# A depthwise convolution on TensorE in eight phases instead of four, sums of squares added by pairs, and another order of the opening

### What is the reference?

```python
y = rms_norm(h, mix_norm_g)
z = y @ w_in + b_in                               # 2048 columns: value, gate, u, v of 512 each
a = value * sigmoid(gate)
a = causal_dwconv(a, conv_a_w, conv_a_b)          # width 31, depthwise, 512 channels
A = silu(layer_norm(a))
v = layer_norm(gelu(v))                           # per 128-frame block, per head of 64 channels:
Bm = gelu(u) * (tril(w_spatial) @ v + b_spatial)
h = h + concat([A, Bm]) @ w_out
y2 = rms_norm(h, ffn_norm_g)
g, v = split(causal_dwconv(y2 @ w_up, conv_f_w))  # width 3, 2 x 2816 columns
h = h + (silu(g) * v) @ w_down
out = rms_norm(h, final_norm_g)
```

### What was edited?

The convolution has 16 channels x 8 phases on the partitions and 5 shifts of 64 positions. Its weight matrices are five units of 32 matrices each and no longer four of 36, so one channel chunk reads from two units. The shuffles have 8 transfers and not 4. The squares of sq1 (from tile 3 on), sq2 (from tile 2 on) and six of the eight of sq3 go as float32 into the buffers of the feed-forward pairs; GpSimd adds them by pairs into bf16, and TensorE sums 4, 4 and 5 blocks instead of 8. In the opening the constants are transferred after the first weight unit, the convolution weights are built later, and the norm of tile 2 stands after the layer norm of tile 1. VectorE issues the statistics of several blocks ahead of their aggregations.

```diff
-SLOT_EL = 4608
+SLOT_EL = 4096
-NPH = 4
-NSH = 9
+NPH = 8
+NCH = 128 // NPH
+NSH = 5
+HC = NSH - 1
...
     if s == "C":
-        return U_CV + item[2]
+        return (U_CV + item[2], U_CV + item[2] + 1)
...
 def make_plan(nt):
...
-    p += [("sq1", 1, range(8)), ("st1", 1), ("r1", 1), ("y1", 1, range(8)), ("cw", 1, 0), ("cw", 1, 1)]
+    p += [("sq1", 1, range(8)), ("st1", 1), ("r1", 1), ("y1", 1, range(8))]
...
-        p += [("cw", 1, 2), ("cw", 1, 3)] if c == 0 else []
+            p += [("cw", 1, 0), ("cw", 1, 1)] if (c, m) == (0, 1) else [("cw", 1, 2), ("cw", 1, 3)][m:m + 1] + [("cw", 1, 4)] * m if c == 2 else []
...
-    p += [("sq1", 2, range(8)), ("st1", 2), ("r1", 2)] if nt >= 2 else []
     p += [("ylc", 1, range(4)), ("ME", 1), ("lna", 1), ("ylc", 0, range(4)), ("ME", 0), ("ra", 1)]
-    p += [("lnb", 1, range(4)), ("sil", 1), ("lna", 0), ("ra", 0), ("lnb", 0, range(4)), ("sil", 0)]
-    p += [("hcp", 2), ("y1", 2, range(8))] if nt >= 2 else []
-    for m in (1, 0):
-        for k in range(KD):
-            p += [("O", m, k), ("xa", m, k)]
+    p += [("lnb", 1, range(4)), ("sil", 1)]
+    p += [("sq1", 2, range(8))] if nt >= 2 else []
+    for k in range(4):
+        p += [("O", 1, k), ("xa", 1, k)]
+    p += [("st1", 2)] if nt >= 2 else []
+    p += [("lna", 0), ("ra", 0), ("lnb", 0, range(4))]
+    p += [("r1", 2), ("hcp", 2), ("y1", 2, range(8))] if nt >= 2 else []
+    p += [("sil", 0)]
+    for k in range(4, KD):
+        p += [("O", 1, k), ("xa", 1, k)]
+    for k in range(KD):
+        p += [("O", 0, k), ("xa", 0, k)]
...
+def paired(s, m):
+
+    return s == "sq3" or (s == "sq2" and m > 1) or (s == "sq1" and m > 2)
...
 (TensorE)
-                    e.wait_ge(ready, n)
-                    o = bank(b0, *((rd, n) if m > 0 else (d_y1, 8) if s == "st1" else (d_yh, 1)))
-                    for k in range(KD):
-                        i = e.matmul(o[:, 0:W], onesm[:], src[:, k, 0:W], start=k == 0, stop=k == KD - 1)
+                    rows = range(KD)
+                    if paired("sq" + s[2], m):
+                        rows = (0, 1, 2, 6, 7) if s == "st3" else range(4)
+                        e.wait_ge(p_sq, pair_no["sq" + s[2], m, 2 if s == "st3" else 3] + 1)
...
+                    for k in rows:
+                        i = e.matmul(o[:, 0:W], onesm[:], src[:, k, 0:W], start=k == 0, stop=k == rows[-1])
...
 (ScalarE)
+            def square(s, m, k, in_):
+
+                n = pair_no[s, m, k // 2]
+                if k % 2 == 0:
+                    e.wait_ge(p_g, NFC * {"sq1": m - 2, "sq2": m - 1, "sq3": m}[s])
+                    if n >= NSET:
+                        e.wait_ge(p_sq, n - NSET + 1)
+                i = e.activation(out=acc[n % NSET][:, k % 2, :], in_=in_, func=AF.Square)
+                if k % 2 == 1:
+                    i.then_inc(a_qp, 1)
...
-                    for q in range(4):
-                        e.dma_start(out=aph[:, q, :, :], in_=a[32 * q:32 * q + 32, :, :, :]).then_inc(s_ain, 16)
+                    for q in range(NPH):
+                        e.dma_start(out=aph[:, q, :, :], in_=a[NCH * q:NCH * q + NCH, :, :, :]).then_inc(s_ain, 16)
...
 (VectorE)
-                    b = it[2]
-                    e.wait_ge(a_gv, n_v(m, b))
-                    mine(e.bn_stats(out=bst[:, b, :], in_=vt_of(m)[:, b, :]))
-                    own_done()
-                    e.bn_aggr(out=(bagh if m == 0 else bag)[:, b, :], in_=bst[:, b, :]).then_inc(d_bag, 1)
+                    for b in it[2]:
+                        e.wait_ge(a_gv, n_v(m, b))
+                        mine(e.bn_stats(out=bst[:, b, :], in_=vt_of(m)[:, b, :]))
+                    for i, b in enumerate(it[2]):
+                        e.wait_ge(d_own, own[0] - len(it[2]) + 1 + i)
+                        e.bn_aggr(out=(bagh if m == 0 else bag)[:, b, :], in_=bst[:, b, :]).then_inc(d_bag, 1)
...
 (GpSimd)
+                    for k in ks:
+                        if k % 2 == 0 and (s, m, k // 2) in pair_no:
+                            n = pair_no[s, m, k // 2]
+                            e.wait_ge(a_qp, n + 1)
+                            e.tensor_tensor(out=(mx if s == "sq3" else sq)[:, k // 2, :], in0=acc[n % NSET][:, 0, :],
+                                            in1=acc[n % NSET][:, 1, :], op=ALU.add).then_inc(p_sq, 1)
...
 (SyncE, opening)
             load_x(1)
+            e.wait_ge(wc[0], cast_val[0])
             e.dma_start(out=consts, in_=consts_d).then_inc(cst2, 16)
```

More of the change, by code:

```diff
@@ L45 @@
 NV = C_EPSL + 1
-K_WS, K_CA, K_SM, K_TR, K_BS = 0, 1024, 1600, 1728, 1856
-NCONST = 2368
-U_OUT, U_UP, U_DN, U_CV, NUNIT = 4, 6, 17, 25, 29
+K_WS, K_CA, K_SM, K_TR, K_BS = 0, 1024, 2304, 2432, 2560
+NCONST = 3072
+U_OUT, U_UP, U_DN, U_CV, NUNIT = 4, 6, 17, 25, 30
 def unit_el(u):
-    return 4096 if u < U_DN else 11 * 256 if u < U_CV else 4 * NSH * 128
+    return 4096 if u < U_DN else 11 * 256 if u < U_CV else 32 * 128
 def source(u, m):
@@ L67, in kept_at, with units_of @@
     return 2 if u >= U_DN else 1
-def unit_of(item):
+def units_of(item):
     s = item[0]
     if s in ("G", "V"):
-        return item[2] // 2
+        return (item[2] // 2,)
     if s == "B":
-        return 2
+        return (2,)
     if s == "U":
-        return 3
+        return (3,)
     if s == "O":
-        return U_OUT + item[2] // 4
+        return (U_OUT + item[2] // 4,)
     if s == "up":
-        return U_UP + item[2] // 2
+        return (U_UP + item[2] // 2,)
     if s == "dn":
-        return U_DN + 2 * item[2] + item[3]
+        return (U_DN + 2 * item[2] + item[3],)
     if s == "C":
-        return U_CV + item[2]
-    return None
+        return (U_CV + item[2], U_CV + item[2] + 1)
+    return ()
 def make_plan(nt):
@@ L106, in make_plan @@
           ("B", 1, 3), ("vb", 1, 3), ("gel", 0, (0,), ()), ("gel", 1, range(4), ())]
-    p += [("bn", 0, 0), ("bn", 1, 0), ("bn", 1, 1), ("bn", 1, 2), ("bn", 1, 3), ("rstd", 0), ("rstd", 1)]
+    p += [("bn", 0, (0,)), ("bn", 1, range(4)), ("rstd", 0), ("rstd", 1)]
     p += [("wsm", 0), ("vln", 0), ("vln", 1)]
@@ L188, in uses_freed @@
     for i, it in enumerate(plan):
-        if (unit_of(it), max(it[1], 1)) in uses:
-            last[uses.index((unit_of(it), max(it[1], 1)))] = i
+        for u in units_of(it):
+            if (u, max(it[1], 1)) in uses:
+                last[uses.index((u, max(it[1], 1)))] = i
         if it[0] == "bh":
@@ L205, in unit_uses @@
     for it in plan:
-        u = unit_of(it)
-        if u is not None and (u < U_CV or it[1] > 1) and (u, max(it[1], 1)) not in uses:
-            uses.append((u, max(it[1], 1)))
+        for u in units_of(it):
+            if (u < U_CV or it[1] > 1) and (u, max(it[1], 1)) not in uses:
+                uses.append((u, max(it[1], 1)))
     return uses
@@ L222, in psum_banks, with pair_numbers @@
     return banks
+def paired(s, m):
+    return s == "sq3" or (s == "sq2" and m > 1) or (s == "sq1" and m > 2)
+def pair_numbers(plan):
+    return {key: n for n, key in enumerate(
+        (it[0], it[1], k // 2) for it in plan if it[0] in ("sq1", "sq2", "sq3") and paired(it[0], it[1])
+        for k in (it[2] if len(it) > 2 else range(KD)) if k % 2 == 0 and (it[0] != "sq3" or k < 6))}
 def n_v(m, b):
@@ L273, in build_nc @@
     bank_no = psum_banks(plan)
+    pair_no = pair_numbers(plan)
     cast_val, keep_val, load_val = {}, {}, {}
@@ L340, in build_nc @@
         vth = bbuf[0][:].unsqueeze(1)
-        guh, cvh_t, cuh_t = (bbuf[1][:, 16 * i:16 * i + 16].rearrange("p (a b) -> p a b", b=4) for i in range(3))
-        cvh, cuh = (t.rearrange("x q c -> x c q") for t in (cvh_t, cuh_t))
+        guh = bbuf[1][:, 0:16].rearrange("p (a b) -> p a b", b=4)
+        cvh_t, cuh_t = (bbuf[1][:, 128 + 32 * i:160 + 32 * i].rearrange("p (a b) -> p a b", b=4) for i in range(2))
+        cvh = cvh_t.rearrange("x q c -> x c q")
+        cuh = cuh_t[:, NPH - 4:NPH, :].rearrange("x q c -> x c q")
         ych, mxh, sqh = (bbuf[1][:, 48 + 16 * i:64 + 16 * i].bitcast(BF16).rearrange("p (k t) -> p k t", t=4)
@@ L456, in pe @@
                         e.wait_ge(d_on, 1)
-                    e.wait_ge(ready, n)
-                    o = bank(b0, *((rd, n) if m > 0 else (d_y1, 8) if s == "st1" else (d_yh, 1)))
-                    for k in range(KD):
-                        i = e.matmul(o[:, 0:W], onesm[:], src[:, k, 0:W], start=k == 0, stop=k == KD - 1)
+                    rows = range(KD)
+                    if paired("sq" + s[2], m):
+                        rows = (0, 1, 2, 6, 7) if s == "st3" else range(4)
+                        e.wait_ge(p_sq, pair_no["sq" + s[2], m, 2 if s == "st3" else 3] + 1)
+                    if s == "st3" or not paired("sq" + s[2], m):
+                        e.wait_ge(ready, n)
+                    o = bank(b0, *((d_y1, 8 * m + 8) if s == "st1" and m in (0, 2) else (d_yh, 1) if m == 0 else (rd, n)))
+                    for k in rows:
```

(76 more changed lines are left out.)

76 lines of the change are left out of this document (36 added, 40 removed).

### Where does the old version spend its time?

How to read it: one execution, slowest core, us unless ns; L and a number is a source line. 1 busy time by engine, 2 the same in 40 slices (tenths; PEclk the granted TensorE clock), 3 DMA queues, 4 the chain that set the end, 5 groups by cost and what they waited for, 6 DMA issues and landing times.

```text
span 1514.0 us, 25166 instructions; the slowest of 8 cores (1507.7 to 1514.0 us)
## 1 busy us (share of the span) xinstructions
PE 1423.6 (94%) x8112; PEld 684.1 (45%) x8112; DVE 896.8 (59%) x1738; ACT 891.3 (59%) x1327; POOL 479.2 (32%) x408
## 2 busy tenths in 40 slices
PE   4958977899999999999999999999999999999996
PEld 2524444344554445444454445444454445544442
DVE  4655685454685457655585557754586556744742
ACT  3264544646667467756658366755658366755751
POOL 0000444402463034601353034601344023611750
PEclk9968999999999999999999999999999999999999
DMA  9799879965599966944686547845577546845642
GB/s 197 153 223 242 191 175 249 215 134 169 182 253 250 245 206 227 270 142 154 206 251 206 173 138 251 258 146 170 190 250 216 167 153 218 236 132 167 201 128 75
DMA packets 151136, 295.52 MB, mean 195 GB/s; under 512 B 6496, under 2 KB 47584, under 8 KB 148832
## 3 DMA queue, kind: packets, MB, share of 16 engines
q1 hardware_dynamic: 123792, 251.70, 52.1%
q0 software_dynamic: 17424, 29.36, 13.0%
q10 hardware_dynamic: 9792, 12.86, 3.6%
HBM read 265.31 MB, written 45.09 MB: 205 GB/s over the span
## 4 chain that ended last, share of the span: by engine, by line
PE 83%; DVE 5%; DMA 5%; ACT 3%; issue 2%; POOL 1%; ACTq 0%; DVEq 0%; SPq 0%; POOLq 0%
PE ps L553 35%; PE ps L577 19%; PE ps L481 11%; PE ps L539 7%; PE ps L489 4%; PE ps L460 3%; PE ps L520 2%; DMA kept<-ring 2%; DMA ring<-wup 1%; DVE vb L844 1%; PE ps L527 1%; DMA ring<-wio 1%; DVE acc L952 1%; DMA xb<-xt 1%; ACT sym L610 1%
## 5 line engine op out<-in xcount | busy, mean ns | idle before, releaser
L553 PE MATMUL ps<-sym,ring 128*128 128x512 bf16 x2816 | 634.6, 382 | 22.4 <-DVE uh L957 12.3
L1031 POOL TENSOR_TENSOR acc<-acc,bb 128x511 f32<-128x511 f32 x176 | 223.5, 1270 | 804.0 <-DVE acc L954 803.9
L553 PEld LDWEIGHTS ps<-sym,ring 128*128 128x128 bf16 x2816 | 273.2, 98 | 351.8 <-issue 34.7
L577 PE MATMUL ps<-g,ring 128*128 128x512 bf16 x1408 | 308.6, 379 | 0.7 <-DVE uh L957 0.7
L724 ACT ACTIVATE acc<-ps,vecs_s 128x512 f32<-128x512 f32 x176 | 136.7, 777 | 268.4 <-PE ps L553 254.9
L949 DVE SCALAR_TENSOR_TENSOR acc<-ps,vecs_s,acc 128x510 f32<-128x510 f32 x176 | 131.4, 747 | 209.8 <-ACT bb L726 205.4
L983 POOL TENSOR_TENSOR g<-acc 128x512 bf16<-128x512 f32 x176 | 226.8, 1290 | 0.0
L577 PEld LDWEIGHTS ps<-g,ring 128*128 128x128 bf16 x1408 | 137.7, 98 | 167.0 <-issue 1.6
L481 PE MATMUL ps<-y,ring 128*128 128x512 bf16 x768 | 177.9, 387 | 0.0
L729 ACT ACTIVATE acc<-ps,vecs_s 128x512 f32<-128x512 f32 x176 | 137.2, 780 | 41.1 <-PE ps L553 41.1
L952 DVE SCALAR_TENSOR_TENSOR acc<-ps,vecs_s,acc 128x510 f32<-128x510 f32 x176 | 131.2, 746 | 27.1 <-ACT acc L729 27.0
(11 more groups left out here) (109 smaller groups left out, 1210.5 us busy)
## 6 DMA issues: line engine op xcount, KB each, us to landing
ring<-kept SPq DMA_DIRECT2D x119, 1024.0 KB, 6.2
ring<-kept SPq DMA_DIRECT2D x48, 704.0 KB, 4.5
ring<-kept SPq DMA_DIRECT2D x24, 1152.0 KB, 8.0
kept<-ring SPq DMA_DIRECT2D x17, 1024.0 KB, 15.0
xb<-xt SPq DMA_DIRECT2D x16, 1024.0 KB, 8.9
out<-xb SPq DMA_DIRECT2D x32, 512.0 KB, 2.9
ring<-wup POOLq DMA_DIRECT2D x11, 1024.0 KB, 16.6
ring<-wdn POOLq DMA_DIRECT2D x16, 704.0 KB, 13.0
```

The source lines that it names most:

```text
L553: i = e.matmul(o, sv[:, k, col:col + 128], y[:, k, :], start=k == 0, stop=k == KD - 1)
L577: ins = e.matmul(o, rv[:, c, i * 128:(i + 1) * 128], g[:, 11 * h + c, :], start=h == 0 and c == 0, stop=h == 1 and c == 10)
L1031: e.tensor_tensor(out=ag[:, 1:TT], in0=ag[:, 1:TT], in1=bbuf[q % 2][:, 0:TT - 1], op=ALU.add).then_inc(p_add, 1)
```

### How fast was the old version?

| what | value |
|---|---|
| time, median of 3 runs | 1517.09 us |
| profiled execution: its own time, its span | 1515.59 us, 1514.0 us |
| PE busy | 1423.6 us, 94% of the span |
| DVE, ACT, POOL busy | 896.8, 891.3, 479.2 us |
| chain that ended last: PE, DVE, DMA | 83%, 5%, 5% |
| 320 to 480 us: PE busy, DMA share | 159.14 of 160 us, 0.74 |
| 800 to 960 us: PE busy, DMA share | 159.14 of 160 us, 0.61 |
| 80 to 120 us: PE busy, granted clock, DMA share | 23.48 of 40 us, 0.70, 1.06 |
| 200 to 240 us: PE busy, DMA share | 29.26 of 40 us, 1.01 |
| 240 to 280 us: PE busy, DMA share | 29.37 of 40 us, 1.07 |

### Did it help?

Slower: a run takes 3.0% more time than it did.

The changed kernel takes 1562.84 us (1561.05 to 1564.95), the kernel before 1516.71 us beside it: a ratio of 1.0304, 95% interval 1.0291 to 1.0316. It is slower by 46 us. The slowest core's span went from 1514.0 to 1563.3 us, although TensorE has less to do: busy 1415.5 us after, 1423.6 before, and part of that busy time is at half clock.

A forecast was written before the change was run, and what follows sets the result against it. The prediction took TensorE to bound the steady tiles and subtracted convolution, norm squares and opening: 1517 - 20 - 10 - 5 = 1482 us, with a range of 1465 to 1502 us.

The forecast's parts named there:

- TensorE sets the time, so a shorter stream shortens the kernel unless another engine becomes late.: Steady tiles: TensorE is busy about 159 of every 160 us, so fewer matmuls shorten the kernel unless another engine becomes late.
- Convolution, 20 us: Convolution matmuls of 64 columns instead of 128: about 2.7 us less per tile, 18 to 22 us over eight tiles.
- Norm squares, 10 us net: Sums of squares: 76 full-width matmuls go, about 16 us; one sum waits 1 to 2 us for GpSimd; 10 us net.
- 0.26 us "with waits": Price per full-width norm matmul, taken as 49.8 / 192; about 0.22 us without waits.
- Opening, 5 us: Before the steady tiles: tile 2's norm leaves the chain, 10.2 us; saturated transfers with one more unit written leave 5 us net.
- The step that was forecast: Opening: squares, sum and root of tile 2 leave the chain ahead of the layer norm, 10.2 us.
- The opposite that was named: TensorE waits for GpSimd at three sums per tile, some 50 us: about 1547 us; slower by over 2% given 0.05.

### Why was the prediction wrong?

The forecast was 1482 us; the kernel took 1562.84 us. The main cause of the slower time is that from up pair 8 to pair 17 of each tile the other engines now set the pace: VectorE is busy without a gap (28.66 of 29.60 us), as it nearly was before (29.61 of 31.20), SyncE's weight load stands behind a store that waits for VectorE, and ScalarE is held by eight transfers of the shuffle. With four VectorE scalings and their stores moved from pairs 11 and 13 to 14 and 15, and nothing else, the changed kernel took 1530.09 us: 33 of the 46 us. With the shuffle alone issued as eight transfers, the kernel before took 1547.51 us beside 1517.73: 30 us, of which some 11 on its slowest core stand for stretches at a granted clock of 0.81 (on cores 0 to 3 the mean span rose by 22 us). The two shares come to more than 46 us, so they overlap. Over tiles 2 to 7 about 34 us of matmuls were taken off TensorE, and 49.0 us more of idle time and some 24 us of slower matmuls came in their place.

**"TensorE sets the time, so a shorter stream shortens the kernel unless another engine becomes late."** This is the step that failed. TensorE was busy 159.14 of 160 us before, but that says only that the others were ready in time, not by how much. In tile 3 the bank for pair 17 came free 0.3 us before TensorE wanted it, and in tile 4 TensorE already waited 0.18 us for it. The condition stood in the sentence, and its price did not stand in the sum. With the convolution made as long as before again, 25 us more of TensorE, the changed kernel took only 5 us more, each time against the kernel before on the same chip.

**The doubled transfers.** The forecast had no term for them. They move the same bytes, but each issue holds ScalarE for about 0.64 us, and eight of them stood between two pairs that TensorE was about to need. The Trainium skill says in "DMA: Bandwidth & Descriptors", section "Issuing engines are not separate DMA queues", that issuing takes time on the sequencer that is usually small relative to the DMA itself. The trace agrees on that ratio (0.64 us against a median of 10.3 us to landing), and it shows that the ratio is not what matters: 2.5 us more met a margin of 0.3. With four of the eight issued from SyncE the wait ahead of pair 17 went (but the time stayed, 1564.03 and 1566.1 us).

**Convolution, 20 us.** The size was right and its worth was not. The forecast took 35 to 40 ns for a 64-column matmul; it measured 30 ns from start to start, and a tile's convolution went from 8.1 to about 4.8 us, where the forecast said 8.7 to 5.9. The saving met the wait ahead of pair 14 (2.15 us in tile 4, for weights behind the store) with 1.7 us of half clock behind it; with the convolution made long again these waits fell from 19.1 to 9.3 us over tiles 2 to 7.

**Norm squares, 10 us net.** The mechanism was right: the sum of the next tile waits for GpSimd, 15.1 us in six waits, where 1 to 2 us each were forecast, and the other two sums have room. But the 16 us taken from TensorE did not stay either: without the pairs the mean span of cores 0 to 3 was 1549.5 us, with them 1554.5. The net gain is none, or a loss of about 5 us. The forecast's price of 0.26 us "with waits" misread its row: 49.8 us is busy time, and the waits, 11.2 us, stand beside it.

**Opening, 5 us.** It went the other way: the first up pair starts at 132.01 us instead of 129.05. The step that was forecast held. From the row sums of the spatial weights to the layer norm's sums it takes 6.15 us (83.05 to 89.20) instead of 16.16 (77.38 to 93.54), 10.0 less, where 10.2 were to leave the chain. But 5.7 us were lost ahead of it: the convolution starts later (55.36 instead of 52.83, after a wait of 4.55 us for the shuffle), and TensorE stands idle for 5.31 us within the last matmuls of the halo's convolution, for which the trace names no releaser. And 7.3 us were lost behind it, from the layer norm's sums to the first up pair (42.8 instead of 35.5), where the sum of tile 2 and behind it the halo's layer norm now stand. What left the chain in one place came back in another, and the forecast had no term for that. No kernel undid the opening alone, nor the other 7.9 us of the first tile, so these 11 us are located and their cause is not shown.

**The opposite that was named**, waits of two or three microseconds at each of three sums, was the wrong one: only one sum waits, and it is not what made the kernel slower.

What stays open: how much the eight issues cost in the changed kernel by themselves. With half of them issued from SyncE, on top of the moved scaling, TensorE ran pairs 14 to 20 without a gap, but ScalarE then waited 22.2 us in all for the data to land (3.2 without it), and the time did not change. A way to have fewer transfers with eight phases was not tried.

### What carries over to other kernels?

A busy share of 99% on the leading engine does not say that shortening it pays. Ask, at each place where it takes a buffer, how long before that the buffer came free, and look for the smallest margin; that margin, and not the idle share of the other engines, is what a change may spend.

A DMA issue is work for the engine that issues it. When a change splits transfers, price the issues at that engine (here 0.64 us each on ScalarE), at the moment where they stand in its order, and look at what stands behind them. The same holds for a queue that mixes loads and stores: a load behind a store inherits the store's wait.

### What did the runs show that was not expected?

A matmul of 64 columns with a full weight load takes 30 ns from its start to the next, one of two columns with such a load 26 ns, and one of 128 columns took 56 ns. Fewer columns still would bring at most some 4 ns per matmul.

A wait of about 2.2 us in a stream that otherwise ran without gaps cost 1.7 us more, since the granted clock fell to 0.50 (1.2 GHz) for some microseconds after it. It was not so after each wait: behind a wait of 2.33 us at the same place, in the kernel with the scaling moved, 80 matmuls took 17.56 us, where after the change as made they took 19.11 behind a wait of 2.20 in one tile and 17.43 behind a wait of 2.08 in another.

In some of the kernels tried, and in neither of the two compared, the granted clock was 0.81 for 15 us at a time on the slowest core: with eight transfers in the kernel before in four tiles, with the stores later in five. On core 0 of the first of these it lasted about 5 us. What brings it on is not shown.
